# First modulation of a diffusion layer: x loaded first, weights as moving operand, two projection tiles interleaved

**Profiler page.** The page is one execution under the profiler, slowest core; times in us unless marked ns, Lnnn a source line. Parts: engine busy times, 40 slices in busy tenths (PEclk is TensorE's granted clock), DMA queues, the critical chain, the costliest instruction groups (busy, mean ns, idle before and its releaser), DMA issues.

```text
span 1181.4 us, 17090 instructions
## 1 busy us (share of the span) xinstructions
PE 1127.4 (95%) x5953; PEld 959.5 (81%) x5953; DVE 940.4 (80%) x1434; ACT 575.2 (49%) x983; POOL 286.2 (24%) x323
## 2 busy tenths in 40 slices
PE   6899999989989999998799999999999999999998
PEld 6887888979988887786688888788888878888886
DVE  3269988779996664459999999999999976868776
ACT  4352446766655765555434444443435444444442
POOL 2100011115455000002545454545420020000010
PEclk9999999989999999999899999999999999999999
DMA  9321556519999414213444454435351476353354
GB/s 367 140 77 62 129 101 114 109 71 230 265 260 265 141 54 160 108 61 99 134 161 146 152 165 149 157 129 183 118 160 59 138 245 243 101 124 98 97 133 110
DMA packets 103090, 171.77 MB, mean 145 GB/s; under 512 B 9322, under 2 KB 62690, under 8 KB 102004
## 3 DMA queue, kind: packets, MB, share of 16 engines
q1 hardware_dynamic: 83540, 106.79, 27.1%
q0 software_dynamic: 19488, 64.17, 22.5%
HBM read 113.26 MB, written 30.41 MB: 122 GB/s over the span
## 4 chain that ended last, share of the span: by engine, by line
PE 45%; DVE 10%; issue 4%; ACT 4%; DVEq 0%; ACTq 0%
PE ps L1622 22%; PE ps L1674 6%; PE ps L1673 6%; PE ps L1672 6%; PE ps L1587 5%; DVE y L2038 2%; DVE w_op L1939 2%; DVE w_raw L1957 1%; DVE y L2034 1%; ACT w_op L1743 1%; ACT y L1831 1%; DVE u L2027 1%; DVE s_sum L1957 1%; ACT h_second L1736 0%; PE ps L1598 0%
## 5 line engine op out<-in xcount | busy, mean ns | idle before, releaser
L1622 PE MATMUL ps<-t_op,w_op 128*128 128x512 f32 x1056 | 247.3, 390 | 3.7 <-DVE cv L2027 2.2
L1622 PEld LDWEIGHTS ps<-t_op,w_op 128*128 128x128 f32 x1056 | 197.8, 188 | 47.3 <-issue 4.0
L1622 PE MATMUL ps<-hx,w_op 128*128 128x512 f32 x792 | 190.3, 394 | 9.6 <-DVE u L2027 7.0
L1622 PEld LDWEIGHTS ps<-hx,w_op 128*128 128x128 f32 x792 | 149.8, 190 | 42.8 <-DVE u L2027 6.5
L1743 ACT ACTIVATE w_op<-w_raw 128x512 fp32r<-128x512 f32 x132 | 79.9, 623 | 195.5 <-DVE w_raw L1957 188.7
L1672 PE MATMUL ps<-dnh,ah 128*128 128x512 f32 x308 | 120.0, 390 | 1.6 <-DVE dnl L2045 1.6
L1674 PE MATMUL ps<-dnh,al 128*128 128x512 f32 x308 | 119.8, 389 | 0.0
L1673 PE MATMUL ps<-dnl,ah 128*128 128x512 f32 x308 | 119.8, 389 | 0.0
L1939 DVE TENSOR_TENSOR w_op<-w_raw,w_op 128x512 fp32r<-128x512 f32 x132 | 101.7, 785 | 9.9 <-ACT w_op L1743 7.8
L1851 ACT ACTIVATE ah<-hid 128x512 fp32r<-128x512 f32 x77 | 48.6, 632 | 116.7 <-PE ps L1674 112.6
L2045 DVE TENSOR_TENSOR al<-hid,ah 128x512 fp32r<-128x512 f32 x77 | 53.2, 691 | 45.9 <-ACT ah L1851 45.4
(11 more groups left out here) (288 smaller groups left out, 2377.4 us busy)
## 6 DMA issues: line engine op xcount, KB each, us to landing
w_raw<-in_w_up SPq DMA_DIRECT2D x44, 512.0 KB, 5.2
wm<-in_w_mod SPq DMA_DIRECT2D x32, 512.0 KB, 5.8
sums<-wm POOLq DMA_DIRECT2D x32, 512.0 KB, 8.0
wd<-in_w_down POOLq DMA_DIRECT2D x44, 256.0 KB, 3.3
w_down_sums<-wd POOLq DMA_DIRECT2D x44, 256.0 KB, 2.8
dn_raw<-w_down_sums SPq DMA_DIRECT2D x44, 256.0 KB, 2.6
hid_scratch<-hid SPq DMA_DIRECT2D x20, 512.0 KB, 4.4
hid<-hid_scratch POOLq DMA_DIRECT2D x20, 512.0 KB, 5.5
```

Source lines behind the costliest of these rows:

```text
L1622: last = pe.matmul(bank_of(p, s), w_op[p][w][:, k, :], rows_of(p, k, v), start=(start and k == 0 and w == 0 and v == 0), stop=(k == KH - 1 ...
```

**Old kernel.**

| what | us |
|---|---|
| profiled execution, its own time | 1183.26 |
| span in the profile | 1181.4 |
| TensorE busy | 1127.4 (95%) |
| VectorE busy | 940.4 (80%) |
| ScalarE busy | 575.2 (49%) |
| ScalarE's first square of x starts (it waited for the load) | 11.94 |
| one split of 128 x 1024 to fp32r on ScalarE, median | 1.06 |
| last context transposes, start | 82.41 |

**Reference program.**

```python
mod = jax.nn.silu(c) @ w_mod[l] + b_mod[l]            # six sections; the first two are used first
sh1, sc1, g1, sh2, sc2, g2 = [m[:, None, :] for m in jnp.split(mod, 6, axis=-1)]
mod_ctx = jax.nn.silu(c_ctx) @ w_mod[l] + b_mod[l]
sh1c, sc1c = mod_ctx[:d], mod_ctx[d:2 * d]
h = modulate(rms_norm(x, norm_mix_w[l]), sh1, sc1)     # h * (1 + scale) + shift
hc = modulate(rms_norm(ctx, norm_mix_w[l]), sh1c, sc1c)
proj = h @ w_in[l]
q, k, v, glu_in = proj[...]                            # glu_in: 8 column tiles of 128
...                                                    # attention, convolution, w_out, gated MLP
```

**Patch.** It changes four things. The loads of x are issued ahead of all weight blocks. The modulation takes the two SiLU vectors as stationary operand and the weights as moving operand, 512 columns at a time; blocks 0, 1 and 7 in full fp32, blocks 2 to 6 split into a high part by ScalarE and a low part by VectorE, both fp32r; the result is a row of 2048 in four banks, which is copied out and turned into columns by small matmuls. The copies of the transposed x are divided between VectorE and ScalarE. Tile 1 of the projection runs interleaved with tile 0, two blocks k behind it, and h is modulated into two buffers of its own, ahead of the wait for the high part.

```diff
-        natw = at(127, "natw", [P, KT, P])
+        w_high = [at(kib, f"w_high{i}", [P, 2 * D], F32R) for i, kib in enumerate((83, 91, 5.25))]
+        wm_low = at(143, "wm_low", [P, KT, 2 * D], F32R)
+        h_full = [at(kib, f"h_full{i}", [P, T]) for i, kib in enumerate((5.25, 9.25))]
+        vec4 = at(127, "vec4", [P, KT, 4])
+        vec4r = at(127.125, "vec4r", [P, KT, 4], F32R)
+        pair_sum = at(127.25, "pair_sum", [P, 2])
+        mod_row = at(119, "mod_row", [P, 2 * D])
+        SPLIT_K = (2, 3, 4, 5, 6)
...
+            def mod_landed(eng, k):
+                if k < 4:
+                    eng.wait_ge(wm_in[k], 16)
+                else:
+                    eng.wait_ge(x_in[k - 4], 48)
+
+            ROWS_AT = len(SPLIT_K)
+            COLUMNS_AT = ROWS_AT + 4
...
+            def copy_at(n):
+                return n // KT * (KT // 2) + n % (KT // 2) + 1
...
-                    sp.dma_start(wm[:, k, :], w_mod[0, k * P:(k + 1) * P, 0:2 * D]).then_inc(wm_in[WM_SEM[k][0]], 16)
-
-                for k in range(2):
-                    load_mod(k)
-                for t in range(TT // 2):
+                    sp.dma_start(wm[:, k, :], w_mod[0, k * P:(k + 1) * P, 0:2 * D]).then_inc(wm_in[k] if k < 4 else x_in[k - 4], 16)
+
+                for t in range(TT):
                     load_x(t)
-                load_mod(2)
-                for t in range(TT // 2, TT):
-                    load_x(t)
-                for k in range(3, KT):
+                for k in range(KT):
+                    if k >= 4:
+                        sp.wait_ge(x_in[k - 4], 32)
                     load_mod(k)
                 sp.dma_start(gw_raw[:], win[:, :, glu_col(0):glu_col(0) + P]).then_inc(gw_in, 16)
...
+                pool.tensor_tensor(out=pair_sum[0:4, :], in0=ident[0:4, 0:2], in1=ident[0:4, 2:4], op=ALU.add).then_inc(const_step, 1)
...
-                    if NXB <= n < NXB + KT:
-                        pe.wait_ge(xT_lo, n - NXB + 1)
-                    elif n >= NXB + KT:
-                        pe.wait_ge(xT_out, n - NXB - KT + 1)
+                    if n >= NXB:
+                        before = n - NXB
+                        if before % KT < KT // 2:
+                            pe.wait_ge(xT_lo, copy_at(before))
+                        else:
+                            pe.wait_ge(xT_out, copy_at(before))
...
-                def mod_item(k):
-                    pe.wait_ge(wm_in[WM_SEM[k][0]], 16 * WM_SEM[k][1])
+                def mod_plain(k):
+                    mod_landed(pe, k)
                     if k == 0:
-                        pe.wait_ge(silu_done, 3)
-                    for j in range(2 * KT):
-                        last = pe.matmul(ps[:, j // 4, j % 4 * P:(j % 4 + 1) * P], wm[:, k, j * P:(j + 1) * P], natw[:, k, :],
-                                         start=(k == 0 and j % 4 == 0), stop=(k == KT - 1), skip_group_check=True)
+                        pe.wait_ge(silu_done, 4)
+                    for b in range(4):
+                        pe.matmul(ps[0:4, b, :], vec4[:, k, :], wm[:, k, half(b)], start=(k == 0), stop=False, skip_group_check=True)
+
+                def mod_high(k):
+                    if k == SPLIT_K[0]:
+                        pe.wait_ge(silu_done, 6)
+                    for b in range(4):
+                        if b % 2 == 0:
+                            pe.wait_ge(wm_hi, 2 * SPLIT_K.index(k) + b // 2 + 1)
+                        last = pe.matmul(ps[0:4, b, :], vec4r[:, k, :], w_high[SPLIT_K.index(k) % 3][:, half(b)], start=False, stop=False, skip_group_check=True)
                     last.then_inc(mod_mm, 1)
 
-                for k in range(3):
-                    mod_item(k)
+                def mod_low(k, end=False):
+                    for b in range(4):
+                        if b % 2 == 0:
+                            pe.wait_ge(wm_lo, 2 * SPLIT_K.index(k) + b // 2 + 1)
+                        last = pe.matmul(ps[0:4, b, :], vec4r[:, k, :], wm_low[:, k, half(b)], start=False, stop=end, skip_group_check=True)
+                        if end:
+                            last.then_inc(mod_mm, 1)
+
+                def mod_columns(b):
+                    if b == 0:
+                        pe.wait_ge(const_step, 5)
+                        pe.wait_ge(xT_out, KT)
+                    if b % 2 == 0:
+                        pe.wait_ge(row_act, b // 2 + 1)
+                    else:
+                        pe.wait_ge(row_dve, b // 2 + 1)
+                    for j in range(4 * b, 4 * b + 4):
+                        last = pe.matmul(ps[:, 6, 2 * j:2 * j + 2], mod_row[0:4, j * P:(j + 1) * P], pair_sum[0:4, :], start=True, stop=True)
+                    last.then_inc(mod_mm, 1)
+
                 for n in range(KT):
                     x_item(n)
-                vectors()
-                mod_item(3)
+                mod_plain(0)
                 for n in range(KT, 2 * KT):
                     x_item(n)
-                for k in range(4, KT):
-                    mod_item(k)
-
-                for n in range(NGL):
+                vectors()
+                mod_plain(1)
+                for k in SPLIT_K[:-1]:
+                    mod_high(k)
+                    mod_low(k)
+                mod_high(SPLIT_K[-1])
+                mod_plain(KT - 1)
+                mod_low(SPLIT_K[-1], end=True)
+                for b in range(4):
+                    mod_columns(b)
+
+                def glu(n, k):
                     b = 2 * (n % 4)
-                    pe.wait_ge(gw_lo, n + 1)
-                    if n == 2:
-                        pe.wait_ge(xT_out, KT + 4)
-                    if n >= 4:
-                        pe.wait_ge(u_done, (n - 4) // 2 + 1)
+                    if k == 0:
+                        pe.wait_ge(gw_lo, n + 1)
+                        if n == 2:
+                            pe.wait_ge(xT_out, KT + 4)
+                        if n >= 4:
+                            pe.wait_ge(u_done, (n - 4) // 2 + 1)
+                    if n == 0:
+                        pe.wait_ge(h_lo, k + 1)
+                    if n == 1 and k >= KT // 2:
+                        ctx_item(2 * KT + k - KT // 2)
+                    for hh in range(2):
+                        o, s = ps[:, b + hh, :], slice(hh * HALF, (hh + 1) * HALF)
+                        pe.matmul(o, gwh[:, n % 2, k, :], hx[:, k, 0, s], start=(k == 0), stop=False)
+                        pe.matmul(o, gwh[:, n % 2, k, :], hx[:, k, 1, s], start=False, stop=False)
+                    for hh in range(2):
+                        o, s = ps[:, b + hh, :], slice(hh * HALF, (hh + 1) * HALF)
+                        last = pe.matmul(o, gwl[:, n % 2, k, :], hx[:, k, 0, s], start=False, stop=(k == KT - 1))
+                    if k == KT - 1:
+                        last.then_inc(gl_mm, 1)
+
+                for k in range(KT):
+                    if k >= 2:
+                        glu(1, k - 2)
+                    glu(0, k)
+                for k in range(KT - 2, KT):
+                    glu(1, k)
+                for n in range(2, NGL):
                     for k in range(KT):
-                        if n == 0:
-                            pe.wait_ge(h_lo, k + 1)
-                        if n == 1 and k >= KT // 2:
-                            ctx_item(2 * KT + k - KT // 2)
-                        for hh in range(2):
-                            o, s = ps[:, b + hh, :], slice(hh * HALF, (hh + 1) * HALF)
-                            pe.matmul(o, gwh[:, n % 2, k, :], hx[:, k, 0, s], start=(k == 0), stop=False)
-                            pe.matmul(o, gwh[:, n % 2, k, :], hx[:, k, 1, s], start=False, stop=False)
-                        for hh in range(2):
-                            o, s = ps[:, b + hh, :], slice(hh * HALF, (hh + 1) * HALF)
-                            last = pe.matmul(o, gwl[:, n % 2, k, :], hx[:, k, 0, s], start=False, stop=(k == KT - 1))
-                    last.then_inc(gl_mm, 1)
+                        glu(n, k)
...
                     act.wait_ge(xT, n + 1)
-                    act.activation(xnT[:, n - KT, HALF:T], ps[:, x_bank(n), :], ACT.Copy).then_inc(xT_out, 1)
+                    act.activation(xnT[:, n % KT, half(n // KT)], ps[:, x_bank(n), :], ACT.Copy).then_inc(xT_out, 1)
+
+                def mod_split(k):
+                    i = SPLIT_K.index(k)
+                    mod_landed(act, k)
+                    if i >= 3:
+                        act.wait_ge(mod_mm, i - 2)
+                        act.wait_ge(wm_lo, 2 * (i - 2))
+                    for r in range(2):
+                        c_ = slice(r * D, (r + 1) * D)
+                        act.activation(w_high[i % 3][:, c_], wm[:, k, c_], ACT.Copy).then_inc(wm_hi, 1)
+
+                def copy_row(b):
+                    act.wait_ge(mod_mm, ROWS_AT + b + 1)
+                    act.activation(mod_row[0:4, half(b)], ps[0:4, b, :], ACT.Copy).then_inc(row_act, 1)
 
                 def norms(r):
...
```

(90 more changed lines are left out.)

**Predicted.** The prediction took a serial chain in the first 85 us of 1181, up to VectorE's gate product, to settle the gain or loss: 1182.1 - 2.5 (modulation) + 0.7 (projection) = 1180.3 us, range 1176 to 1185.

**After the run.** New time over old: 1.0077, so slower.

The changed kernel takes 1192.72 us (median of 12 runs), the kernel before 1182.02 us on the same chip: a ratio of 1.0077 [1.0058, 1.0095]: slower by 9 us by the ratio, by 10.7 by the medians. The forecast was 1180.3 us in a range of 1176 to 1185.

What follows compares the result with a forecast made beforehand.

Steps and rivals of the forecast that it cites:

- modulation: 2.5 us gained: First stage, up to the modulation's end: done at 50.5 us instead of 53, so 2.5 us gained.
- 1.5 us added for a slow clock: In the modulation: TensorE idles more early on, so 1.5 us were added to its end near 49 us.
- a remainder without a size: End of the modulation: one plain block, last low part, row copies and column matmuls, done near 49 us, not sized singly.
- projection: 0.7 us lost: Projection tiles 0 and 1: tile 1 ends about 32 us after the modulation, against 31.3 before, so 0.7 us lost.
- Both stalls of TensorE that I had named: Interleaved loop: first context transposes wait for the normalised context, last for ScalarE's copy; near 3 us each.
- nothing behind that stage changes: Behind the first 85 us: nothing changes, so gain or loss is settled where projection tile 1 ends.
- The strongest way to the other side: Modulation: TensorE stays at lower clock through plain and split blocks, ends near 56, kernel 1186 us; no separate chance given.

**Why the prediction was wrong.**

It forecast 1180.3 us, a gain of 2 us; the kernel became slower (1192.72 us against 1182.02, ratio 1.0077). Lost clock below means an execution's span times one less its mean granted clock, that is the time that TensorE's lower level takes from it. The gate product is VectorE's multiplication of projection tiles 0 and 1, which needs the end of tile 1. The main cause is the projection part (tile 1 interleaved with tile 0, and h modulated ahead): put alone into the kernel before it gives a ratio of 1.0066. It does so in two ways. The context transposes inside the interleaved loop make most of the 4.0 us by which tile 1, and with it the gate product, is late (88.47 against 84.5); and TensorE spends more time at its lower clock, with 19.8 us of lost clock in the mean execution against 15.7.

- **The step "modulation: 2.5 us gained" failed.** The forecast had the modulation done, columns included, near 49 us, and at 50.5 with 1.5 us added for a slow clock; it was done at 52.96, and h started at 53.56 instead of 53.06. So the part lost 0.5 us. Two terms made the 4.0 us between 49 and 52.96. VectorE's ten splits took 11.43 us (forecast 12.2) but began at 33.86 and not near 31, behind eight small copies that took 2.89 us where they had taken 0.76; they ended 1.8 us late. And from there to the columns it took 7.7 us and not 5.5: the row has to be turned into columns, and I had that and the copies in a remainder without a size. The 16 matmuls with 4 x 128 stationary and two moving columns, in full fp32 and recorded twice each, took 3.70 us, 116 ns a record. The Trainium skill (TensorE: Matmul & The Clock Gate, section LDWEIGHTS) says that a weight load is priced by its columns and not by its rows, 128 / 1.2 = 107 ns; the trace agrees with 116 ns for four rows, where records with 128 rows and 128 moving columns took 113 (14.46 us for 128). The 1.5 us that I added for a slow clock wasn't needed: the granted clock was 1.00 between 20 and 50 us. With the modulation part alone the kernel had its gate product at 85.07 and a ratio of 1.0031.
- **The step "projection: 0.7 us lost" was mis-sized: it lost 3.5.** From the start of h to the gate product it took 34.9 us (before 31.4, forecast about 32). Both stalls of TensorE that I had named, at the first and the last context transposes, are in the trace, of 1.58 and 2.78 us (forecast about 3 each), so the stalls are not what I sized too low. What I lacked: tile 0 ended later than I had it (ScalarE's table load for its sigmoid came 26.8 us after h started, against 18.7 before; I had priced the stalls and not this), and after the second stall the granted clock was 0.63 and 0.52 in the next two windows of 2 us, just for the last matmuls of tile 1, which is 1.7 us of lost clock. With the transposes moved behind both tiles, and all else of the change kept, the gate product came at 83.94; that shows that the transposes, and not the order of the tiles, made it late.
- **The step "nothing behind that stage changes" failed, as far as time goes: the code there is the same, the clock is not.** In the profiled executions 4.0 us of difference at the gate product had become 8.0 at the end, and 3.4 us of that are lost clock in two stretches, 350 to 370 and 570 to 590 us, which cost 3.4 us each before and 5.1 each after. A late start as such need not be made larger: 3.6 us of spare matmuls ahead of the last modulation block raised the mean span by 3.4 us and left the lost clock at 16.0. But lost clock depends on when the later idle stretches come: with 1.8 us of spare matmuls behind the eighth projection tile the kernel took 6.4 us more by the ratio, with 3.6 us at the same place 4.6 more (the intervals overlap), and the lost clocks were 22.5 and 16.6 us, where the kernel before has 15.4 to 16.3. The kernel with the transposes moved behind, whose gate product was 0.6 us sooner than before, was still slower (1.0042), with 21.3 us of lost clock.
- The Trainium skill (TensorE: Matmul & The Clock Gate, section What's actually happening) holds that activity releases the clock, and that the moment of release varies from run to run with the phase of the hardware's monitor; the spread within one kernel (13.0 to 31.0 us of lost clock in ten executions of the projection part alone) agrees. It puts the penalty of the ramp below 1% of a typical kernel's span; in this kernel, where the clock falls in several stretches, all of them together took 15.7 of 1183.0 us, or 1.3%, before, and 22.5 of 1189.5, or 1.9%, with the 1.8 us behind the eighth tile.
- The strongest way to the other side that I gave (lower clock through the modulation, 1186 us) didn't happen there. Up to 90 us both profiled executions lost 5.1 us of clock, the changed one 3.1 of them between 50 and 60 us and 1.7 after the second stall; what it lost beyond that came behind.
- Open: the share of each. Taking the whole lost clock off the span leaves 4.0 us for the changed kernel, but 1.2 us for the projection part alone, whose gate product was as late. At the 0.72 us of span that went with a microsecond of lost clock over 163 executions, 5.1 and 3.1 us are left, 0.8 with the transposes behind both tiles, 3.2 and 3.8 for the two delays of 3.6 us, and 1.2 and 1.9 for those of 1.8; that fits better, but it is a reading after the fact. And that lost clock changes with the moment was shown by shifts of the kernel before; that in the changed kernel it is the moment and nothing else that raises it is argued from this, not shown. Nor was it tested whether the kernel before stands at a moment that happens to suit the clock: two kernels whose gate product was sooner than its 84.5, the one with the transposes behind (83.94) and the one with only the new order of work on h (84.05), were slower too, by 1.0042 and 1.0029 [1.0000, 1.0058].

**What to carry to other kernels.**

When work of another chain (here the context transposes) stands in a loop that is pulled forward, check each of its waits at the new time: both waits were hidden when the tiles ran in turn. A row result needs a way back into columns, and each small fp32 matmul with 128 stationary columns cost 231 ns here (two records of 116), with four rows and two moving columns. Where a kernel has several idle stretches of TensorE, 1.8 us of added work moved the time by 6.4 us, with 6.2 us more of lost clock, so a small gain should be judged by many executions and by the lost clock beside the time.

**What the runs showed of the hardware that I had not expected.**

- A delay of 1.8 us came with more lost clock than one of 3.6 us at the same place (22.5 against 16.6 us), and with no less time (6.4 against 4.6 us by the ratio, intervals overlapping).
- After the same short idle stretch near 240 us TensorE was granted 0.50 for all of 245 to 255 while fully busy in one kernel (1.8 us of delay), and 0.87 in another (before). Over 235 to 265 us eleven profiled executions lost either 3.4 to 3.5 us of clock (seven) or 8.5 to 10.2 (four).
- Eight small copies on VectorE took 2.89 us while GpSimd cleared a tile of 128 x 4264, and 0.76 us where it did not.
- Lost clock and span go together over 151 executions of ten kernels (before and the nine experiments) with a correlation of 0.84.
- Matmuls of 128 x 4 stationary and 128 x 512 moving in full fp32 took 3.60 us per weight block, as much as the 128 x 128 form with the weights stationary (14.46 / 4 = 3.6): in full fp32, turning the operands round gained no TensorE time.
